# Six orders of steps by slot number, own orders for the first slots and the drain, first norms in pieces

### What is the reference?

```python
def layer(x, cond, s0_h, s0_r, pos, p):
    mod = silu(cond) @ p["ada_w"] + p["ada_b"]                  # six shifts and scales
    h = rmsnorm(x, p["norm_mix"]) * (1.0 + sc_m) + sh_m         # for layer 0: "n1"
    y, S_a, S_b = token_mixers(h, p, s0_h, s0_r, pos)
    x = x + g_m * y
    h = rmsnorm(x, p["norm_ffn"]) * (1.0 + sc_f) + sh_f
    gate, up = split(h @ p["w_up"])
    return x + g_f * ((silu(gate) * up) @ p["w_down"]), S_a, S_b

def token_mixers(h, p, s0_h, s0_r, pos):
    qa, zf, zb, ia, ga, qb, kb, vb, gb = split(h @ p["w_in"])
    lg_f, k_f = hgrn_gate(zf, p["lb"][0]); lg_b, k_b = hgrn_gate(zb, p["lb"][1])
    o_a, S_a = bidirectional_scan(silu(qa), k_f, k_b, ia, lg_f, lg_b, s0_h)
    o_a = head_norm(o_a, p["hgrn_norm"], center=False) * silu(ga)
    # qb, kb: rotated by position (samples only); fixed decay per head
    o_b, S_b = bidirectional_scan(qh, kh, kh, vb, gam_f, gam_b, s0_r)
    o_b = head_norm(o_b, p["ret_norm"], center=True) * silu(gb)
    return concatenate([o_a, o_b]) @ p["w_out"], S_a, S_b
```

### Which lines change?

The four slot programs (TensorE, ScalarE, VectorE, GpSimd) choose among nine orders instead of two: slot 0 of layer 0; slots 1 to 3 of layer 0; slots from 40 on; and for the others by t mod 10: 0, 1, 2 to 4, 5, 6, and 7 to 9. Every order holds the same pieces as before. The tables that count the groups (`tensor_groups` and its two companions) follow them. The norms of blocks 1 to 4 of layer 0 are cut into pieces of two of their eight parts and put between the pieces of slots 0 to 3; the loads of their `x` and of the first gate weights move to fit. The outputs that end in slots 45 to 47 are stored by GpSimd, with a semaphore of their own.

```diff
@@ tensor_program: one of the new orders, t % 10 in 2, 3, 4 @@
             def slot(l, t):
-                if Slot(t).hgrn_proj is not None:
-                    gate_f(l, t)
-                    gate_b(l, t)
-                    transposes(l, t, 3)
-                    query(l, t)
-                    state_sums(l, t, 3)
-                    output_gate(l, t)
-                    outputs(l, t, 1)
-                    outputs(l, t, 2)
-                    transposes(l, t, 2)
-                    scores(l, t)
-                    values(l, t)
-                    ada_tiles(l, t)
-                    state_sums(l, t, 2)
-                    head_squares(l, t)
...
+                elif 1 < t % 10 < 5:
+                    gate_b(l, t)
+                    query(l, t)
+                    output_gate(l, t)
+                    transposes(l, t, 3)
+                    outputs(l, t, 1)
+                    outputs(l, t, 2)
+                    gate_f(l, t)
+                    state_sums(l, t, 3)
+                    scores(l, t)
+                    transposes(l, t, 2)
+                    head_squares(l, t)
+                    values(l, t)
+                    state_sums(l, t, 2)
+                    ada_tiles(l, t)
...
@@ scalar_program: norm pieces inside slots 1 to 3 of layer 0 @@
+                elif l == 0 and t < 4:
+                    if t != 45:
+                        keys_out(l, t, 3)
+                    root(("n1", 0, t + 1))
+                    keys_out(l, t, 2)
+                    head_square(l, t)
+                    query_logits(l, t)
+                    gate_logits(l, t, 1)
+                    stage_states(l, t, 3)
+                    shifts(t + 1, 0)
+                    gate_logits(l, t, 0)
...
+                    squares(t + 2, 0)
+                    shifts(t + 1, 1)
+                    squares(t + 2, 1)
...
@@ vector_program: the same slots as above, t % 10 in 2, 3, 4 @@
+                elif 1 < t % 10 < 5:
+                    value_means(l, t)
+                    chain_start(l, t, 3)
                     if t != 45:
                         end(l, t)
+                    chain_steps(l, t, 3, 0, 1)
+                    gate_sums(l, t, 0, 0)
+                    gate_sums(l, t, 0, 1)
+                    chain_start(l, t, 2)
+                    output_silu(l, t)
+                    query_gate(l, t)
+                    chain_steps(l, t, 3, 1, 2)
...
@@ gpsimd_program @@
+            def store_output(l, j):
+
+                kind, h, i = item(j)
+                gw_.wait_ge(s["oc"], C("oc", (l, j)))
+                po.dma_start(out=oc_d[l, ORDER2[l][i], :, kind * 4 + h, :], in_=och[:, :]).then_inc(s["oc_late"], 16)
+
             first_casts()
             gw_.wait_ge(setup_dve, 11)
-            load_gate(0, 1, 0)
+            gw_.wait_ge(s["x_in%d" % x_buffer(-1, 1)], 16)
...
                         slot(l, st[1])
...
+                        if st[1] >= 45:
+                            store_output(l, Slot(st[1]).end)
@@ sync_program @@
-                        if w.end is not None:
+                        if w.end is not None and t < 45:
```

More of the change, by code:

```diff
@@ L197, in tensor_groups @@
     w = Slot(t)
-    if Slot(t).hgrn_proj is not None:
+    if l == 0 and t == 0:
+        g += one("t3", l, w.second)
+        g += one("zf", l, w.hgrn_proj)
+        g += one("t2", l, w.first)
+        g += one("ss", l, w.sum)
+        g += one("zb", l, w.hgrn_proj)
+        g += one("g", l, w.out)
+        g += one("v", l, w.value)
+        g += one("q", l, w.hgrn_proj)
+        g += score_groups(l, w.second)
+        g += [("ada",) + x for x in ada_of(l, t)]
+    elif l == 0 and t < 4:
+        g += one("t2", l, w.first)
+        g += one("q", l, w.hgrn_proj)
+        g += one("zb", l, w.hgrn_proj)
+        g += one("t3", l, w.second)
+        g += one("zf", l, w.hgrn_proj)
+        g += score_groups(l, w.second)
+        g += [("ada",) + x for x in ada_of(l, t)]
+        g += one("v", l, w.value)
+        g += one("ss", l, w.sum)
+        g += one("g", l, w.out)
+    elif t >= 40:
+        g += one("t3", l, w.second)
+        g += one("g", l, w.out)
+        g += one("t2", l, w.first)
+        g += one("v", l, w.value)
+        g += [("ada",) + x for x in ada_of(l, t)]
+        g += score_groups(l, w.second)
+        g += one("ss", l, w.sum)
+    elif t % 10 == 0:
+        g += one("g", l, w.out)
+        g += one("t3", l, w.second)
+        g += one("t2", l, w.first)
         g += one("zf", l, w.hgrn_proj)
         g += one("zb", l, w.hgrn_proj)
+        g += [("ada",) + x for x in ada_of(l, t)]
+        g += score_groups(l, w.second)
+        g += one("q", l, w.hgrn_proj)
+        g += one("v", l, w.value)
+        g += one("ss", l, w.sum)
+    elif t % 10 == 1:
         g += one("t3", l, w.second)
+        g += one("zb", l, w.hgrn_proj)
         g += one("q", l, w.hgrn_proj)
@@ L207, in tensor_groups @@
         g += [("ada",) + x for x in ada_of(l, t)]
-        g += one("ss", l, w.sum)
-    else:
+    elif 1 < t % 10 < 5:
+        g += one("zb", l, w.hgrn_proj)
+        g += one("q", l, w.hgrn_proj)
+        g += one("g", l, w.out)
+        g += one("t3", l, w.second)
+        g += one("zf", l, w.hgrn_proj)
+        g += score_groups(l, w.second)
+        g += one("t2", l, w.first)
+        g += one("ss", l, w.sum)
+        g += one("v", l, w.value)
+        g += [("ada",) + x for x in ada_of(l, t)]
+    elif t % 10 == 5:
+        g += one("t3", l, w.second)
+        g += one("v", l, w.value)
+        g += one("t2", l, w.first)
+        g += one("k", l, w.ret_proj)
+        g += one("g", l, w.out)
+        g += [("ada",) + x for x in ada_of(l, t)]
+        g += score_groups(l, w.second)
+        g += one("q", l, w.ret_proj)
+        g += one("rk", l, roped(l, w.ret_proj))
+        g += one("ss", l, w.sum)
+        g += one("rq", l, roped(l, w.ret_proj))
+    elif t % 10 == 6:
+        g += one("v", l, w.value)
         g += one("t3", l, w.second)
         g += one("g", l, w.out)
-        g += [("ada",) + x for x in ada_of(l, t)]
-        g += one("q", l, w.ret_proj)
+        g += score_groups(l, w.second)
+        g += one("t2", l, w.first)
+        g += one("q", l, w.ret_proj)
+        g += one("k", l, w.ret_proj)
+        g += one("ss", l, w.sum)
+        g += [("ada",) + x for x in ada_of(l, t)]
+        g += one("rq", l, roped(l, w.ret_proj))
+        g += one("rk", l, roped(l, w.ret_proj))
+    else:
+        g += one("g", l, w.out)
+        g += one("t3", l, w.second)
+        g += one("v", l, w.value)
         g += one("t2", l, w.first)
@@ L227, in scalar_groups @@
     w = Slot(t)
-    if Slot(t).hgrn_proj is not None:
-        g += one("t3", l, w.second)
-        g += one("zf", l, w.hgrn_proj)
+    if l == 0 and t == 0:
+        g += one("g", l, w.out)
+        g += one("t2", l, w.first)
+        g += one("zf", l, w.hgrn_proj)
+        g += one("zb", l, w.hgrn_proj)
+        g += one("q", l, w.hgrn_proj)
+        g += one("ss", l, w.sum)
+        g += one("t3", l, w.second)
+        g += one("v", l, plain(l, w.value))
+    elif l == 0 and t < 4:
+        g += one("t3", l, w.second)
+        g += one("t2", l, w.first)
+        g += one("q", l, w.hgrn_proj)
+        g += one("zb", l, w.hgrn_proj)
+        g += one("zf", l, w.hgrn_proj)
+        g += one("ss", l, w.sum)
+        g += one("g", l, w.out)
+        g += one("v", l, plain(l, w.value))
+    elif t >= 40:
+        g += one("t3", l, w.second)
+        g += one("t2", l, w.first)
+        g += one("g", l, w.out)
+        g += one("v", l, plain(l, w.value))
+        g += one("ss", l, w.sum)
+    elif t % 10 == 0:
+        g += one("t3", l, w.second)
+        g += one("g", l, w.out)
+        g += one("zf", l, w.hgrn_proj)
+        g += one("t2", l, w.first)
+        g += one("zb", l, w.hgrn_proj)
+        g += one("q", l, w.hgrn_proj)
+        g += one("v", l, plain(l, w.value))
+        g += one("ss", l, w.sum)
+    elif t % 10 == 1:
+        g += one("t3", l, w.second)
         g += one("zb", l, w.hgrn_proj)
@@ L239, in scalar_groups @@
         g += one("g", l, w.out)
+        g += one("k", l, w.ret_proj)
+        g += one("t2", l, w.first)
+        g += one("v", l, plain(l, w.value))
         g += one("q", l, w.ret_proj)
-        g += one("t2", l, w.first)
-        g += one("k", l, w.ret_proj)
-        g += one("v", l, plain(l, w.value))
         g += one("ss", l, w.sum)
@@ L251, in vector_groups @@
     w = Slot(t)
-    if Slot(t).hgrn_proj is not None:
+    if l == 0 and t == 0:
+        g += one("v", l, w.ret_value)
+        g += one("g", l, w.out)
+        g += one("q", l, w.hgrn_proj)
+        g += score_groups(l, w.second)
+        g += [("ada",) + x for x in ada_of(l, t)]
+    elif l == 0 and t < 4:
+        g += one("q", l, w.hgrn_proj)
+        g += score_groups(l, w.second)
+        g += [("ada",) + x for x in ada_of(l, t)]
+        g += one("v", l, w.ret_value)
+        g += one("g", l, w.out)
+    elif t >= 40:
```

(107 more changed lines are left out.)

663 lines of the change are left out of this document (572 added, 91 removed).

### Where does the old version spend its time?

The page is one execution under the profiler, slowest core; times in us unless marked ns, Lnnn a source line. Parts: engine busy times, 40 slices in busy tenths (PEclk is TensorE's granted clock), DMA queues, the critical chain, the costliest instruction groups (busy, mean ns, idle before and its releaser), DMA issues.

```text
span 2665.1 us, 48523 instructions; the slowest of 8 cores (2634.4 to 2665.1 us)
## 1 busy us (share of the span) xinstructions
PE 2289.6 (86%) x15745; PEld 1197.1 (45%) x15992; DVE 1322.0 (50%) x2588; ACT 1277.6 (48%) x2112; POOL 843.0 (32%) x932
## 2 busy tenths in 40 slices
PE   1568787878699999999986979797779999999997
PEld 1335454545344444444444545454534444444443
DVE  3658778788323222222226888888732323222221
ACT  4847667676424232323236777777652313131311
POOL 0257868686200000000016787878520000000000
PEclk6779999999899999999998999999989999999987
DMA  9574655753464646464617556673236464645452
GB/s 265 106 122 86 112 99 100 122 99 71 156 219 157 217 159 215 158 194 143 189 65 149 98 106 108 106 126 77 95 113 217 156 217 157 219 158 187 132 163 96
DMA packets 139797, 381.81 MB, mean 143 GB/s; under 512 B 12576, under 2 KB 35360, under 8 KB 137120
## 3 DMA queue, kind: packets, MB, share of 16 engines
q1 hardware_dynamic: 111904, 300.04, 35.8%
q0 software_dynamic: 27648, 78.66, 19.5%
HBM read 421.64 MB, written 74.45 MB: 186 GB/s over the span
## 4 chain that ended last, share of the span: by engine, by line
PE 61%; ACT 10%; issue 9%; DVE 7%; DMA 6%; POOL 6%; DVEq 0%; SPq 0%; ACTq 0%; another core or an unknown queue 0%; POOLq 0%
PE pj L809 53%; DMA o_cat<-och_s 3%; DVE u_s L1631 2%; PE pj L845 2%; PE pj L829 2%; DMA tn_s<-ada_w 1%; DMA rh_s<-ada_w 1%; ACT hT_s L1185 1%; POOL rh_s L2062 1%; ACT L1344 1%; ACT rh_s L1344 1%; POOL rh_s L2117 1%; DVE rh_s L1696 1%; POOL rsn_s L2131 1%; DVE och_s L1711 1%
## 5 line engine op out<-in xcount | busy, mean ns | idle before, releaser
L809 PE MATMUL pj<-hT_s,rh_s 128*128 128x512 bf16 x3448 | 779.3, 386 | 18.4 <-ACT hT_s L1185 12.1
L809 PEld LDWEIGHTS pj<-hT_s,rh_s 128*128 128x128 bf16 x3520 | 348.4, 99 | 444.5 <-issue 70.2
L1940 DVE TENSOR_TENSOR rh_s<-pj,u_s 128x512 bf16<-128x512 f32 x220 | 152.1, 692 | 592.2 <-PE pj L809 508.6
L809 PE MATMUL pj<-rh_s 128*128 128x512 bf16 x1725 | 398.5, 385 | 3.8 <-DVE rh_s L1940 1.9
L1489 ACT ACTIVATE u_s<-pj 128x512 f32<-128x512 f32 x220 | 130.7, 594 | 474.1 <-PE pj L809 473.8
L809 PEld LDWEIGHTS pj<-rh_s 128*128 128x128 bf16 x1760 | 173.2, 99 | 215.7 <-issue 29.7
L1631 DVE SCALAR_TENSOR_TENSOR u_s<-u_s,g_s,pP 128x128 f32<-128x128 f32 x624 | 214.4, 344 | 83.8 <-PE pP L886 35.4
L809 PE MATMUL pj<-hT_s,hw_s 128*128 128x512 bf16 x951 | 223.7, 387 | 8.2 <-issue 6.1
L1854 DVE SCALAR_TENSOR_TENSOR rr_s<-pj,small_s,rr_s 128x512 f32<-128x512 f32 x96 | 72.1, 751 | 220.9 <-PE pj L809 215.5
L809 PE MATMUL pj<-hT_s,gw_s 128*128 128x512 bf16 x634 | 161.4, 400 | 7.1 <-ACT rsh_s L1364 6.0
L809 PE MATMUL pj<-hT_s,rr_s 128*128 128x512 bf16 x602 | 155.1, 400 | 8.9 <-DVE small_s L1528 3.0
(11 more groups left out here) (182 smaller groups left out, 3594.6 us busy)
## 6 DMA issues: line engine op xcount, KB each, us to landing
rh_s<-w_up_b SPq DMA_DIRECT2D x220, 512.0 KB, 3.7
rh_s<-w_down_b SPq DMA_DIRECT2D x80, 704.0 KB, 4.1
w_up_b<-w_up POOLq DMA_DIRECT2D x44, 512.0 KB, 6.9
tn_s<-ada_w POOLq DMA_DIRECT2D x80, 256.0 KB, 4.8
rh_s<-w_out_b SPq DMA_DIRECT2D x40, 512.0 KB, 4.0
rr_s<-xT SPq DMA_DIRECT2D x8, 2048.0 KB, 11.5
ro_s<-rope SPq DMA_DIRECT2D x32, 512.0 KB, 5.7
w_down_b<-w_down POOLq DMA_DIRECT2D x16, 704.0 KB, 9.0
```

The source lines that it names most:

```text
L809: i = pe.matmul(po[:, :], lhsT=w[:, kc, :], rhs=src[:, kc, :], start=(kc == 0), stop=(kc == nk - 1))
L1940: ve.tensor_tensor(out=act[:, j, :], in0=pu[:, :], in1=gate[j % 2], op=ALU.mult).then_inc(s["pj_dve"], 1)
```

### What were the times without the change?

| | before |
|---|---|
| median of 3 runs, us | 2656.04 |
| lowest to highest, us | 2655.99 to 2663.92 |
| profiled execution, own time, us | 2666.1 |
| its span (slowest core), us | 2665.1 |
| spans of the 8 cores, us | 2634.4 to 2665.1 |
| TensorE matmul busy | 2289.6 us, 86% |
| VectorE busy | 1322.0 us, 50% |
| ScalarE busy | 1277.6 us, 48% |
| GpSimd busy | 843.0 us, 32% |
| granted TensorE clock, mean of the 8 cores | 0.941 to 0.965 |

### What was predicted before the run?

The prediction took no single engine to set the pace where the change acts, but in-order programs waiting for one another. It summed 12 + 25 + 5 - 6 = 36 us won, giving 2620 us, range 2578 to 2661 us.

### Faster or slower?

Change in run time: -0.8%.

The changed kernel takes 0.992 of the time before, with a 95% interval of 0.9892 to 0.9949: 2630.45 and 2635.74 us, against a median of 2659.98 us (the mean of the two over that median is 0.990, inside the interval). The profiled execution took 2630.45 us by its own time and spans 2629.4 us; the cores span 2605.5 to 2629.4 us at granted clocks of 0.953 to 0.967. TensorE is busy 2268.2 us, 86% as before.

The account below looks back on a forecast made before the run.

Parts of the forecast that it names:

- Cutting the norm into pieces fills them; I take 12 us: First slots: norm pieces between the slot's own steps fill TensorE's waits for ScalarE, winning 12 of 35 us idle.
- Distinct orders take a sixth of 150 us, 25 us: Steady slots: separate orders by kind of head or mixture win 25 us of TensorE's 150 us idle time.
- VectorE at 80% is nearly as full: Steady slots: VectorE is nearly as full and its chain stays as long, so only a sixth of 150 us is won.
- The drains lose perhaps 5 us: Drains: about 5 us shorter, in part because stores no longer stand in SyncE's queue.
- 6 us given back to a lower granted clock and to new waits: Loss term of the sum: a lower granted clock and new waits take back 6 us.
- The way to the other side: New orders meet badly, about 90 slots each 0.3 us longer, VectorE's state chain later: 2683 us; slower by over 0.3% 0.14.

### Why was the prediction right in sum and wrong in two of its steps?

The forecast was 2620 us, 1.4% faster, by 12 us from the first slots, 25 us from the steady slots, 5 us from the drains (slots from 40 on), less 6 us. Measured were 2630 and 2636 us, a ratio of 0.992, some 21 us; the two times themselves lie 27 us below the median before, but 7.5 us of such a difference in the profiles is in the last stretch, which the change leaves alone. The sum came near by luck: one term gave nothing, and in another a large gain and a large loss met.

**The main cause.** The gain is made by the new orders of the slots that project a retention head (t mod 10 from 5 to 9). With them alone the kernel took 2611.77 us in one run, against a median of 2660.1 us before on that chip: slots 8 to 39 fell from 434.3 to 422.2 us in layer 0 and from 434.1 to 423.5 us in layer 1, slots 0 to 7 from 140.5 to 129.9 and from 101.4 to 95.1 us, 39.6 us in all. The new orders of the HGRN slots, alone, lengthened slots 8 to 39 by 6.0 and 14.1 us, and the four stretches together by 21.6 us. All six won 20.6 us there (ratio 0.9916 by themselves), near the difference of the two, so about half of what the retention orders give is given back by the other three. With the HGRN orders taken out of the change its ratio was 0.9868.

Part of what the retention orders remove can be named: on core 6 TensorE's wait for GpSimd's gated keys fell from 9.9 to 3.8 us in 360 us of layer 1, and its wait for the output bank that VectorE frees from 16.6 to 10.0 us in 410 us of layer 0. The granted clock differs too. In slots 8 to 39 of both layers together TensorE was granted the lower of its two levels (1.2 GHz) for 55 us before, 41 us with the retention orders alone, 75 us with the HGRN orders alone and 54 us in the changed kernel (means of the 8 cores). At half speed such time costs at most half of itself, so this is an estimate of up to 7 of the 22.7 us that the retention orders win there and up to 10 of the 20.1 us that the HGRN orders cost; in the whole change it cancels. Which single piece of an order does it was not tried.

**"Cutting the norm into pieces fills them; I take 12 us": this step failed.** The new orders of slots 0 to 3 with the norms in pieces, alone, had the ratio 0.9992 (0.9967 to 1.0018). They brought the first projection from 64.5 to 55.8 us, since that no longer stood behind square sums of a block whose `x` landed at 60.6 us, and slots 0 to 7 grew from 140.5 to 148.8 us. There TensorE waited 28.3 us, in five waits on core 2, for adaLN weight tiles, where it had waited 3.7 us before. The forecast had looked only at the waits for ScalarE (18.6 and 8.2 us on core 6) and gave the tiles no term. With one tile less in each of slots 1 to 3 the slots were only 5.9 us shorter, as squares (12.9 us) and the query gate (10.9 us) came next. The wait that a trace names is the last of several that end close together, and taking it away shows the next. The tiles' two buffers are asked for only when read, and in the changed kernel that is 2.2 us behind a 2 MB load of `x` from another engine and 0.6 us behind 1 MB of `w_out`. By the Trainium skill ("DMA: Bandwidth & Descriptors", section "Issuing engines are not separate DMA queues"), transfers issued by different engines run on the same 16 DMA engines and interleave. The trace agrees: these loads landed within 4.3 us of each other, and TensorE was released 17.9 us after the tiles were issued. Tiles issued 11.2 us behind `x`, in the kernel before, landed after 5.2 us. The forecast also misread one wait: the 8.2 us put down to scaled keys were the transposes' wait for a PSUM bank that ScalarE's sigmoid of the gates frees.

**"Distinct orders take a sixth of 150 us, 25 us": the size was near by luck, and the place was not the one given.** The six orders alone gave 0.84%, some 22 us, of which 6.6 us lie in slots 8 to 39 of both layers and 10.9 us in slots 0 to 7 of layer 0. The forecast made no difference between the new orders; three of them lost. In slots 0 to 7 of layer 0, slot 7 had waited 8.8 us on core 2 for a tile that stood third in the old order. The position of this piece explains only part: with it moved back in the old retention order those slots were 4.5 us shorter, the long stretches 12.6 and 12.1 us longer, and the kernel slower (1.0065). In the change the long stretch of layer 1 gained nothing (434.1 to 434.5 us): TensorE's wait for GpSimd's keys fell from 19.2 to 5.9 us, that for the bank of the query gate rose to 11.3 us and that of the retention sums for transposed keys from 5.3 to 14.1 us.

**"VectorE at 80% is nearly as full": right in part.** With some 32 us more work for VectorE in each (its mask multiplications done twice) the long stretches grew by 19.1 and 15.9 us. The Trainium skill ("PSUM — Partial Sum Buffer", section "Engine vs sequencer instructions") has ScalarE, VectorE and GpSimd take their queues strictly in order and matmuls start and complete in program order. The trace agrees: a piece that waits holds everything behind it, and the moved tile brought TensorE waits of 9.5 us at the tile and 7.3 us at the values for VectorE's cosines, in 360 us on core 6.

**"The drains lose perhaps 5 us": 2.5 us by the traces** (50.4 to 49.0 and 40.0 to 38.9 us), which is no more than such a stretch varies by. With the old drain order behind the six new ones layer 0 took 53.1 us there. How much the stores by GpSimd have in it was not tried alone.

**"6 us given back to a lower granted clock and to new waits": over the kernel the clock did not fall.** It was 0.941 to 0.965 before and 0.953 to 0.967 after, though in the first 90 us of slots on core 6 it went from 0.75 to 0.70. The new waits are those above, and they were larger.

The way to the other side, new orders that meet badly on the chip, is real: it is what the three HGRN orders do, with +14.1 us in one stretch, only not all six. Open is why taking them out of the full change won 11.3 us in layer 1 and nothing in layer 0.

### What carries over to other kernels?

When several in-order engines are all about 80% busy, count a wait that is to be removed only down to the wait that ends next behind it, and ask above all which buffer or bank a moved piece takes, who frees it, and which large transfers it is issued behind. Time sets of reordered steps separately, by kind of step: here one half won twice what the whole did, and moving a single piece cost 12 us in each of two stretches. Compare pipelines by events that both versions have, on all cores, and first see how well such a stretch repeats where nothing changed; windows at fixed times and the total hide which stage paid.

### What did the runs show of the hardware?

Slots 0 to 7 of layer 0 varied by core from 133.9 to 146.0 us before and from 133.9 to 148.4 us after, with the same program on each; with the six orders alone they took 128.5 to 130.7 us on all cores. That an order with slack behind its transfers keeps their uneven ends out of the time is a likely reason and not shown; on core 2, from about 66 to 205 us, TensorE waited 14.3 us for adaLN tiles before and 1.8 us with the six orders alone. One stretch of about 682 us of feed-forward took 704 and 705 us on two cores of one die in an execution whose other six cores were even: at its end the granted clock was 0.76 on these two and 1.00 on a third core of that die.
